# Expert weights as halves of the contraction, and another order of the high and low parts around the outputs

## The chip, the cores and the metric

The kernel runs on one core of one Trainium2 chip. The metric is the device time of one execution in microseconds. The kernel before took 2238.97 us (median of 3 runs, 2237.63 to 2241.27).

## What is computed

Two residual layers on 528 tokens of width 1024 (16 meta tokens and 512 real ones). Each layer has a mixer (not touched here) and then a routed mixture of 16 experts, each of which takes its own 66 tokens:

```python
aff = jax.nn.softmax((u @ w_router).astype(jnp.float32), axis=-1)
gate, idx = lax.top_k(jnp.swapaxes(aff, 1, 2), cap)          # cap = 66
xs = u[bidx, idx]
hdn = jax.nn.silu(jnp.einsum('becd,edf->becf', xs, w_gate)) * jnp.einsum('becd,edf->becf', xs, w_up)
ys = jnp.einsum('becf,efd->becd', hdn, w_down) * gate[..., None].astype(u.dtype)
return jnp.zeros_like(u).at[bidx, idx].add(ys)
```

Each expert has three float32 matrices of 1024 x 1024, 4 MiB each. 2 layers x 16 experts make 32 experts, and all of their weights come from device memory.

## The kernel before

**A product in three terms.** The float32 operands are split into a rounded high part and a low part, and a product is high x high + low x high + high x low. `high_part` (L568, ScalarE, a copy of 128x4096 into one of four buffers `wh`) makes the high part of a weight unit, and `low_part` (L576, VectorE, a subtraction in place in the ring slot) the low part. One matmul has 66 tokens as its stationary side, 128 rows of the contraction, and 512 weight columns as its moving side; all go through L147.

**Units.** An expert's weights come as six units of 2 MiB, one in each of six ring slots. Before, a unit is all 1024 rows by 512 columns: gate left, up left, gate right, up right, down left, down right (0 to 5). `stream_moe` (L186 to L195) issues one transfer for each unit on SyncE's queue, in that order, as soon as `ring_used` of the slot says that TensorE has done with the unit that lay in it. In memory a unit's rows are pieces of 2 KB.

**The order of TensorE** (`pe_body`, L520) for one expert: products 0, 1 and 2 (24 matmuls each: 8 blocks of the contraction by 3 terms), then four transposes of the left half of the hidden values (`turn_hidden(0)`, L538), product 3, the first half of the contraction of product 4, `turn_hidden(1)`, half of the next expert's tokens (`turn_xs`, L507), the first half of 5, the other half of the tokens, and the second halves of 4 and 5. That is 144 matmuls and 16 transposes. `w_hi` is waited for ahead of a product, `w_lo` ahead of its last term.

**ScalarE** (`act_body`, L595): high parts of units 2, 3, 4, 5 and of the next expert's 0 and 1, the two `silu` (L600, from a bank of PSUM), the high parts of the hidden values (`hidden_high`, L605) and of the tokens (`x_high`, L585). `high_part` 3 and 0, and 5 and 2, share one buffer `wh`, so each waits until TensorE has used the other (`BEFORE`, L364).

**VectorE** (`dve_body`, L632): the six low parts, the two products of silu and up (`hidden_values`, L637), `hidden_low` (L642), the tokens' copy and low part (L628, L593), and the two scaled outputs (L665). Before, the low part of unit 5 stands ahead of the second `hidden_values`.

**GpSimd** (`pool_body`, L675): gathers the next expert's tokens (L672) and adds the outputs to the residual by an indirect DMA (L684), which waits for both outputs.

Every queue is in order, written out by hand; experts 1 to 14 are a loop on each engine. In the loop, nothing holds the engines together but the semaphores.

## Time and profile before

| | |
|---|---|
| median of 3 runs | 2238.97 us |
| the profiled execution: its own time | 2238.25 us |
| its span, first to last instruction | 2236.1 us |
| PE busy in the span | 2010.3 us (90%) |
| DVE busy | 1492.5 us (67%) |
| ACT busy | 1051.6 us (47%) |
| DMA in the expert stretches, mean rate | about 370 GB/s |

PE is TensorE (PEld its weight loads), DVE VectorE, ACT ScalarE, POOL GpSimd, SP SyncE. The two expert stages run from 568 to 1138 us and from 1662 to 2228 us. A timeline row has start, duration, engine, line, operation and tiles; a duration runs until the last element is written, and the next instruction of an engine starts somewhat before that, so a sum over an engine is made from start to start.

### The profile page before, as it was taken

How to read it: one execution, taken by the hardware profiler on the slowest of the kernel's cores; microseconds unless marked ns; L12 is line 12 of the kernel's file. 1: busy time of each engine (PE TensorE's matmuls, PEld its weight loads, DVE VectorE, ACT ScalarE, POOL GpSimd, SP SyncE). 2: the span in 40 equal slices, each digit the busy share in tenths (PEclk: the TensorE clock that was granted, in tenths of full speed). 3: DMA queues.
4: the chain of work that ended last, by engine and by line, in shares of the span. 5: the costliest groups of instructions: out<-in, count | busy, mean ns of one | idle time of the engine just before them, and what ended most of it. 6: DMA issues, size and time to landing. Idle time of an engine off the chain costs nothing. (4 is left out here: it accounts for less than half of the span.)

```text
span 2236.1 us, 24355 instructions
## 1 busy us (share of the span) xinstructions
PE 2010.3 (90%) x9106; PEld 1294.9 (58%) x9106; DVE 1492.5 (67%) x1625; ACT 1051.6 (47%) x1005; POOL 485.7 (22%) x198
## 2 busy tenths in 40 slices
PE   6999998794899999999949997998939999999997
PEld 4777654563555555555526775665725555555554
DVE  4736165526788888888844433464288888888886
ACT  3431232301566666766632222342136666666663
POOL 1000010100133242433332201000012423334241
PEclk9999966895899999999979996578869999999999
DMA  5222200025699999999931224111349999999994
GB/s 164 76 76 78 106 8 13 1 77 191 232 363 374 368 370 373 366 378 365 372 122 38 76 76 142 47 57 49 143 164 337 369 374 368 373 369 371 370 368 154
DMA packets 250117, 487.38 MB, mean 218 GB/s; under 512 B 17060, under 2 KB 25764, under 8 KB 250056
## 3 DMA queue, kind: packets, MB, share of 16 engines
q1 hardware_dynamic: 227568, 444.72, 55.5%
q0 software_dynamic: 7168, 17.32, 3.5%
q10 hardware_dynamic: 15320, 24.53, 3.1%
q8 instruction: 39, 0.64, 0.1%
q14 instruction: 22, 0.18, 0.0%
HBM read 467.56 MB, written 17.30 MB: 217 GB/s over the span
## 5 line engine op out<-in xcount | busy, mean ns | idle before, releaser
L579 DVE TENSOR_TENSOR ring_r<-ring,arena_r 128x4096 fp32r<-128x4096 f32 x192 | 848.4, 4420 | 116.4 <-ACT arena_r L574 114.7
L147 PE MATMUL bank<-arena_r 128*66 128x512 f32 x3072 | 756.2, 396 | 2.9 <-DVE arena_r L593 2.9
L574 ACT ACTIVATE arena_r<-ring 128x4096 fp32r<-128x4096 f32 x192 | 692.2, 3623 | 132.2 <-PE bank L147 118.6
L147 PEld LDWEIGHTS bank<-arena_r 128*66 128x66 f32 x3072 | 414.9, 138 | 275.4 <-DVE arena_r L593 3.3
L147 PE MATMUL bank<-ring_r,arena_r 128*66 128x512 f32 (+2 forms) x2024 | 518.0, 397 | 16.7 <-DVEq L124 11.5
L147 PEld LDWEIGHTS bank<-ring_r,arena_r 128*66 128x66 f32 (+2 forms) x2024 | 292.6, 145 | 196.7 <-DVEq L124 11.9
L147 PE MATMUL bank<-ring_r 128*128 128x512 f32 x896 | 216.9, 394 | 0.0
L147 PEld LDWEIGHTS bank<-ring_r 128*128 128x128 f32 x896 | 166.2, 188 | 35.1
L684 POOL DMA_INDIRECT h_mid<-arena,small x16 | 79.6, 4973 | 350.5 <-DVE arena L665 350.5
L684 POOL DMA_INDIRECT out_h<-arena,small x16 | 75.5, 4720 | 354.4 <-DVE arena L665 354.4
L672 POOL DMA_INDIRECT arena<-h_normed,small x32 | 135.1, 4222 | 28.8 <-POOL small L669 27.7
L147 PE MATMUL bank<-ring_r,uT_r 128*128 128x512 f32 (+1 forms) x496 | 125.2, 395 | 0.0
L600 ACT ACTIVATE arena<-bank 66x512 f32<-66x512 f32 x64 | 38.1, 595 | 173.4 <-PE bank L147 173.4
L226 DVE TENSOR_TENSOR ring_r<-ring,ring_r 128x4096 fp32r<-128x4096 f32 x16 | 70.8, 4422 | 50.9 <-ACT ring_r L221 50.3
L147 PEld LDWEIGHTS bank<-ring_r,uT_r 128*128 128x128 f32 (+1 forms) x496 | 83.0, 167 | 31.9
L680 POOL COPY small<-small 66x1 uint32 (+1 forms) x32 | 92.1, 2880 | 37.6 <-DMA h_mid<-arena,small 20.6
L226 POOL TENSOR_TENSOR ring_r<-ring,ring_r 128x4096 fp32r<-128x4096 f32 x2 | 17.6, 8815 | 326.0 <-ACT ring_r L221 326.0
L270 ACT ACTIVATE arena<-arena 128x1024 f32<-128x1024 f32 (+1 forms) x20 | 21.2, 1060 | 142.1 <-DVE arena L1512 120.7
L221 ACT ACTIVATE ring_r<-ring 128x4096 fp32r<-128x4096 f32 x18 | 65.1, 3614 | 32.7 <-PEq L239 25.9
L1704 ACT ACTIVATE uT<-uT,small 128x256 f32<-128x256 f32 x64 | 32.5, 508 | 101.2 <-DVE small L1756 100.8
L585 ACT ACTIVATE arena_r<-arena 128x264 fp32r<-128x264 f32 x64 | 27.2, 425 | 92.7 <-DVE arena L628 92.7
L1512 DVE TENSOR_TENSOR arena<-bank,arena 128x512 f32<-128x512 f32 (+1 forms) x20 | 13.8, 690 | 81.4 <-PE bank L147 72.6
(270 smaller groups left out, 1880.0 us busy)
## 6 DMA issues: line engine op xcount, KB each, us to landing
ring<-in_expert_w_gate SPq DMA_DIRECT2D x64, 2048.0 KB, 12.9
ring<-in_expert_w_up SPq DMA_DIRECT2D x64, 2048.0 KB, 14.1
ring<-in_expert_w_down SPq DMA_DIRECT2D x64, 2048.0 KB, 11.2
ring<-in_even_w_in SPq DMA_DIRECT2D x8, 2048.0 KB, 9.3
ring<-in_odd_w_in SPq DMA_DIRECT2D x6, 2048.0 KB, 8.9
uT<-in_rpb_tiles ACTq DMA_DIRECT2D x16, 512.0 KB, 3.8
ring<-in_even_w_out SPq DMA_DIRECT2D x2, 2048.0 KB, 8.2
arena<-h_mid ACTq DMA_DIRECT2D x8, 512.0 KB, 5.3
```

Of the source, the lines that this page charges most:

```text
L147: ins = pe.matmul(ps, high(still[a_](k)), high(moving[b_](k)), start=start and first, stop=stop and last)
L221: act.activation(high(ring[:, h]), ring[:, s], ACT.Copy).then_inc(self.hi, 1)
L226: eng.tensor_tensor(high(ring[:, s]), ring[:, s], part(ring[:, h]), ALU.subtract).then_inc(self.lo, 1)
L270: act.activation(self.junk[0:n], H[0:n, t], ACT.Square, accum_out=self.ss[0:n, t:t + 1]).then_inc(self.sq, 1)
L574: act.activation(high(self.wh[self.HIGH_OF[j]]), ring[:, s], ACT.Copy).then_inc(self.w_hi, 1)
L579: dve.tensor_tensor(high(ring[:, s]), ring[:, s], part(self.wh[self.HIGH_OF[j]]), ALU.subtract).then_inc(self.w_lo, 1)
L585: act.activation(high(self.xTh[:, 4 * half:4 * half + 4]), self.xT[:, 4 * half:4 * half + 4], ACT.Copy).then_inc(self.x_hi, 1)
L600: act.activation(self.sg[:, half * BLK:half * BLK + BLK], bank[2 * half][0:CAP, :], ACT.Silu).then_inc(self.silu, 1)
L672: pool.indirect_dma_start(out=self.xs, out_offset=None, in_=self.normed, in_offset=bass.IndirectOffsetOnAxis(ap=self.idxg, axis=0)).then_i ...
L680: pool.tensor_copy(self.idxs, self.idx[:, bass.ds(e, 1)]).then_inc(self.idx_s, 1)
L684: pool.indirect_dma_start(out=self.resid, out_offset=bass.IndirectOffsetOnAxis(ap=self.idxs, axis=0), in_=self.y_sb, in_offset=None, compu ...
L1704: act.activation(self.P[u % 2], self.P[u % 2], ACT.Exp, bias=mn, scale=-1.0, accum_out=self.sum[:, g % 2, j:j + 1])
```

## The change

A unit becomes 512 rows by all 1024 columns (gate top, up top, gate bottom, up bottom, down top, down bottom), so that its rows in memory are pieces of 4 KB; the slot holds four blocks of the contraction by 1024 columns. Both halves of the columns are accumulated in two banks at once. TensorE hands the left half of "up" and of "down" on ahead of the unit's end (`up_first`, `down_first`). The transposes of the left hidden half stand in the middle of product 3, those of the right half a third into product 4. The scaled outputs move from VectorE to ScalarE, behind the next expert's high parts 0 and 1, and VectorE's low parts are in another order. Unused semaphores go.

```diff
         def stream_moe(sp, layer):
-            half = [0, 0, 1, 1, 0, 1]
+            rows = [0, 0, 1, 1, 0, 1]
...
-                    sp.dma_start(ring[:, s], w[bass.ds(e, 1), :, :, BLK * half[j]:BLK * (half[j] + 1)]
+                    sp.dma_start(full_rows(ring[:, s]), w[bass.ds(e, 1), :, 4 * rows[j]:4 * rows[j] + 4, :]
                                  .rearrange("e p k c -> p (e k) c")).then_inc(ring_in[s], 16)
...
+                def run(banks, lhs, j, rows, terms, halves_, ks=range(4)):
+                    for half in halves_:
+                        for a_, b_ in terms:
+                            w = weights(j, b_, half)
+                            for k in ks:
+                                ins = pe.matmul(bank[banks[half]][0:CAP, :], high(lhs[a_](4 * rows + k)), high(w(k)),
+                                                start=(rows == 0 and (a_, b_, k) == (0, 0, 0)),
+                                                stop=(rows == 1 and (a_, b_, k) == (0, 1, 3)))
+                    return ins
...
+                HIGHS, LOWS = ((0, 0), (1, 0)), ((0, 1),)
+                GATE, UP, DOWN = (0, 2), (1, 3), (4, 5)
+                pe.wait_ge(self.x_lo, self.nth(e, 2, 1))
...
+                whole(0)
+                run(GATE, x, 0, 0, HIGHS, (0, 1))
+                rest(0)
+                run(GATE, x, 0, 0, LOWS, (0, 1)).then_inc(used(0), 1)
...
-                turn_hidden(0)
-                product(3, x, 3).then_inc(used(3), 1)
-                pe.wait_ge(self.h_lo, self.nth(e, 2, 1))
+                whole(3)
+                run(UP, x, 3, 1, HIGHS, (0,))
+                rest(3)
+                run(UP, x, 3, 1, LOWS, (0,)).then_inc(self.up_first, 1)
+                run(UP, x, 3, 1, HIGHS, (1,))
+                turn_hidden(0)
+                run(UP, x, 3, 1, LOWS, (1,)).then_inc(used(3), 1)
+                pe.wait_ge(self.h_hi, self.nth(e, 2, 1))
                 self.freed(pe, self.y, e, 2)
-                product(4, hid, 4, range(4))
+                whole(4)
+                run(DOWN, hid, 4, 0, ((0, 0),), (0, 1))
                 turn_hidden(1)
                 if not last:
                     self.turn_xs(pe, e + 1, 0)
-                product(5, hid, 5, range(4))
+                pe.wait_ge(self.h_lo, self.nth(e, 2, 1))
+                run(DOWN, hid, 4, 0, ((1, 0),), (0, 1))
+                rest(4)
+                run(DOWN, hid, 4, 0, LOWS, (0, 1)).then_inc(used(4), 1)
+                whole(5)
+                pe.wait_ge(self.h_lo, self.nth(e, 2, 2))
+                run(DOWN, hid, 5, 1, HIGHS, (0,))
                 if not last:
                     self.turn_xs(pe, e + 1, 1)
-                pe.wait_ge(self.h_lo, self.nth(e, 2, 2))
-                product(4, hid, 4, range(4, KB)).then_inc(used(4), 1)
-                product(5, hid, 5, range(4, KB)).then_inc(used(5), 1)
+                rest(5)
+                run(DOWN, hid, 5, 1, LOWS, (0,)).then_inc(self.down_first, 1)
+                run(DOWN, hid, 5, 1, HIGHS + LOWS, (1,)).then_inc(used(5), 1)
...
                 self.high_part(act, e, 2)
-                silu(0)
                 self.high_part(act, e, 3)
                 self.high_part(act, e, 4)
+                silu(0)
                 silu(1)
+                self.high_part(act, e, 5)
                 hidden_high(0)
-                self.high_part(act, e, 5)
+                hidden_high(1)
                 if not last:
                     self.high_part(act, e + 1, 0)
-                hidden_high(1)
-                if not last:
                     self.x_high(act, e + 1, [0])
                     self.high_part(act, e + 1, 1)
+                out_rows(0)
+                out_rows(1)
+                if not last:
                     self.x_high(act, e + 1, [1])
...
                 self.low_part(dve, e, 2)
                 self.low_part(dve, e, 3)
+                self.low_part(dve, e, 4)
                 hidden_values(0)
-                self.low_part(dve, e, 4)
                 hidden_low(0)
-                self.low_part(dve, e, 5)
                 hidden_values(1)
                 hidden_low(1)
                 if not last:
                     self.xT_copy(dve, e + 1, [0])
+                self.low_part(dve, e, 5)
+                if not last:
+                    self.x_low(dve, e + 1, [0])
                     self.low_part(dve, e + 1, 0)
                     self.xT_copy(dve, e + 1, [1])
-                    self.x_low(dve, e + 1)
-                self.freed(dve, self.scattered, e, 16)
...
+                    self.x_low(dve, e + 1, [1])
+                    self.low_part(dve, e + 1, 1)
```

Both `silu` now wait for unit 2, the first `hidden_values` for `up_first`, and `out_rows` is a ScalarE copy with the gate as its scale, which waits for `down_first` (left half) or for unit 5 (right half).

## Rows read from the trace of the kernel before

**Rows 1.** The page, busy time of the two busiest engines over the span.

```profile
PE 2010.3 (90%) x9106; PEld 1294.9 (58%) x9106; DVE 1492.5 (67%) x1625; ACT 1051.6 (47%) x1005; POOL 485.7 (22%) x198
```

**Rows 2.** Busy time by stretch, one expert's period: us, engines, granted clock, DMA share, GB/s.

```profile
700.00:735.43 35.43, 34.47 (x162) 20.62 (x161) 31.02 (x17) 24.05 (x13) 12.69 (x4) 1.00 1.05 370
```

**Rows 3.** Waits over ten experts (700 to 1054.3 us): total us, times, longest.

```profile
ACT arena_r L574 <- PE bank L147: 41.0, 21, 2.5
DVE ring_r L579 <- ACT arena_r L574: 34.1, 21, 1.7
PEld bank L542 <- DVE arena L637: 14.4, 10, 1.4
```

**Rows 4.** Timeline of TensorE in one expert: start, duration, idle before in brackets.

```profile
1036.02 3.85 PE L147 MATMUL bank<-arena_r 128*66 128x512 f32 x16
...
1041.55 3.85 PE L147 MATMUL bank<-arena_r 128*66 128x512 f32 x16
...
1047.09 0.41 PE L542 MATMUL bank<-ident,arena 66*128 66x66 f32 x4
1047.30 3.88 PE L147 MATMUL bank<-arena_r 128*66 128x512 f32 x16
...
1054.72 1.10 PE L147 MATMUL bank<-ring_r,arena_r 128*66 128x512 f32 x4
1056.78 0.47 PE L542 MATMUL bank<-ident,arena 66*128 66x66 f32 x4 [0.97 <-DVE arena L637]
1057.08 0.41 PE L513 MATMUL bank<-ident,arena 66*128 66x66 f32 x4
```

**Rows 5.** Timeline of ScalarE and VectorE in the same expert.

```profile
1047.29 0.59 ACT L600 ACTIVATE arena<-bank 66x512 f32<-66x512 f32 x1 [3.45 <-PE bank L147]
...
1047.78 0.38 ACT L605 ACTIVATE arena_r<-bank 128x264 fp32r<-128x264 f32 x1
1048.05 3.63 ACT L574 ACTIVATE arena_r<-ring 128x4096 fp32r<-128x4096 f32 x1
...
1051.71 4.43 DVE L579 TENSOR_TENSOR ring_r<-ring,arena_r 128x4096 fp32r<-128x4096 f32 x1 [1.65 <-ACT arena_r L574]
...
1056.05 0.67 DVE L637 TENSOR_TENSOR arena<-arena,bank 66x512 f32<-66x512 f32 x1
...
1057.28 0.39 ACT L605 ACTIVATE arena_r<-bank 128x264 fp32r<-128x264 f32 x1 [0.52 <-PE bank L542]
...
1057.71 0.43 DVE L642 TENSOR_TENSOR arena_r<-bank,arena_r 128x264 fp32r<-128x264 f32 x1 [0.98 <-ACT arena_r L605]
1058.06 0.42 DVE L628 TENSOR_TENSOR arena<-bank,gcol 128x264 f32<-128x264 f32 x1
```

**Rows 6.** Groups of ScalarE by line and form: count, busy us, mean ns.

```profile
L600 ACT ACTIVATE arena<-bank 66x512 f32<-66x512 f32 x64 | 38.1, 595 | 173.4 <-PE bank L147 173.4
L1167 ACT ACTIVATE uT<-bank,arena 16x512 f32<-16x512 f32 x8 | 5.3, 662 | 0.0
```

**Rows 7.** Timeline of SyncE's queue: issues of weight transfers.

```profile
1000.93 0.37 SPq L194 DMA_DIRECT2D ring<-in_expert_w_gate  x1
...
1027.90 3.14 SPq L194 DMA_DIRECT2D ring<-in_expert_w_down  x2
1036.36 0.37 SPq L194 DMA_DIRECT2D ring<-in_expert_w_gate  x1
```

**Rows 8.** The tile "ring" over ten experts (700 to 1054 us): time to landing.

```profile
DMA to landing us min/median/max: 8.5/13.2/15.1
```

**Rows 9.** The DMA view of one expert's period (700 to 735.43 us).

```profile
DMA packets 6454, 13.10 MB, mean 370 GB/s; under 512 B 188, under 2 KB 188, under 8 KB 6454
q1 hardware_dynamic: 6230, 12.56, 98.1%
```

**Rows 10.** Stretches filled by one kind of transfer; the last two columns are DMA share and GB/s.

```profile
700.00:709.00 9.00, 8.04 (x44) 4.91 (x43) 8.02 (x7) 6.92 (x5) 0.00 (x0) 1.00 1.05 387
...
5.70:8.50 2.80, 0.00 (x0) 0.00 (x0) 0.00 (x0) 0.00 (x0) 0.00 (x0) 1.00 1.03 413
...
1547.00:1549.00 2.00, 2.00 (x8) 0.69 (x7) 0.00 (x0) 0.00 (x0) 0.00 (x0) 0.71 0.98 397
...
1153.80:1156.00 2.20, 0.00 (x0) 0.00 (x0) 0.00 (x0) 0.00 (x0) 0.00 (x0) 0.50 0.95 367
```

More of the change, by code:

```diff
@@ L362, in trunk @@
             hidden = [hidden0, hidden1]
+            up_first, down_first, y_due = sem("moe_up_first"), sem("moe_down_first"), sem("moe_y_due")
             HIGH_OF = [0, 1, 2, 0, 3, 2]
@@ L520, in pe_body, with weights, whole, rest @@
             def pe_body(self, pe, e, last):
-                def weights(j):
-                    s, _, _ = self.units(j)
-                    return (lambda k: self.wh[self.HIGH_OF[j]][:, k]), (lambda k: ring[:, s, k])
                 x = (lambda k: self.xTh[:, k]), (lambda k: self.xT[:, k])
                 hid = (lambda k: self.hTh[:, k]), (lambda k: self.hTl[:, k])
-                def product(b, lhs, j, ks=range(KB)):
+                def weights(j, part_, half):
+                    s, _, _ = self.units(j)
+                    w = full_rows(self.wh[self.HIGH_OF[j]] if part_ == 0 else ring[:, s])
+                    return lambda k: w[:, k, BLK * half:BLK * half + BLK]
+                def run(banks, lhs, j, rows, terms, halves_, ks=range(4)):
[7 more added lines that the diff above has]
+                    return ins
+                def whole(j):
                     pe.wait_ge(self.w_hi, self.nth(e, MOE_UNITS, j + 1))
-                    low = lambda: pe.wait_ge(self.w_lo, self.nth(e, MOE_UNITS, j + 1))
-                    return product3(pe, bank[b][0:CAP, :], lhs, weights(j), ks, ks[0] == 0, ks[-1] == KB - 1,
-                                    order=((0, 0), (1, 0), (0, 1)), before_last=low)
+                def rest(j):
+                    pe.wait_ge(self.w_lo, self.nth(e, MOE_UNITS, j + 1))
                 def used(j):
@@ L596, in silu @@
                 def silu(half):
-                    s, _, n = self.units(2 * half)
+                    s, _, n = self.units(2)
                     act.wait_ge(ring_used[s], e + n + 1)
@@ L633, in hidden_values @@
                 def hidden_values(half):
-                    s, _, n = self.units(2 * half + 1)
-                    dve.wait_ge(ring_used[s], e + n + 1)
+                    if half:
+                        s, _, n = self.units(3)
+                        dve.wait_ge(ring_used[s], e + n + 1)
+                    else:
+                        dve.wait_ge(self.up_first, self.nth(e, 1, 1))
                     dve.wait_ge(self.silu, self.nth(e, 2, half + 1))
```

37 lines of the change are left out of this document (23 added, 14 removed).

## Prediction

> **What bounds the kernel now.** The page's busy times come first: TensorE is busy for 90% of the span, VectorE for 67% [rows 1]. The stretches by window say where: in the expert stages one period is 35.43 us, TensorE is busy in 34.47 of it, at full clock, and the DMA engines' share is 1.05 [rows 2]. So two things are nearly full at once, and the waits have to tell which sets the period. They show no engine waiting for a transfer. ScalarE waits for TensorE, VectorE for ScalarE, and TensorE for one thing, VectorE's L637 (the product of silu and up), ten times in ten experts, 1.4 us each [rows 3]. The period is TensorE's work and that wait.
>
> From start to start, 24 matmuls take 1041.55 - 1036.02 = 5.53 us, 0.2305 each, and four transposes 0.21 us. Ahead of the second group of hidden transposes the last four matmuls start at 1054.72 and would be done issuing at 1055.64, but the transposes start at 1056.78, 1.14 us later; then they take 0.30 us in place of 0.21 [rows 4]. The stall costs 1.23 us in each expert. Its cause stands in VectorE's rows: L579 there (the low part of unit 5, waiting for ScalarE's high part) runs 1051.71 to 1056.05 from start to start, and L637 has to queue behind it though silu and up were ready long before [rows 5]. Without it the period is 35.43 - 1.23 = 34.20 us. Checked from below: 144 x 0.2305 + 4 x 0.21 = 34.03.
>
> **Part 1: TensorE's order.** As many matmuls of the same form, as many transposes; I cost the new loop of halves, the two banks open at once and the wider slot view at nothing. The stationary side (66 tokens) changes as often as before. What is left is whether a new wait appears. I lay the new order out from t = 0 at unit 0 with the steps of rows 4: unit 1 at 5.5, unit 2 at 11.1, unit 3 at 16.6, its left half given up at 19.4, first transposes at 21.2, unit 4 at 22.4, second transposes at 24.2, tokens at 24.4, unit 4's second term at 24.6, unit 5 at 28.3, tokens at 30.2, the left low term at 30.4, end at 34.1.
>
> **Part 2: ScalarE and VectorE against that.** Steps from start to start, from rows 5: silu 0.49, hidden high 0.27 to 0.39, low part 4.34, hidden product 0.68, the small VectorE ones 0.35 (1057.71 to 1058.06); a high part 3.51 to 3.63. A finished product reaches ScalarE 0.20 after TensorE's next start, transposes 0.50 after their own start [rows 4, 5].
> - silu 0 and 1 start at 16.8, high 5 at 17.8 to 21.3; first hidden high at 21.7 to 22.1. TensorE asks for it at 22.4: slack 0.3.
> - hidden product left: up is there at 19.6, done 20.3, asked for at 21.2. Right: unit 3 is done at 22.6, product done at 23.2, asked for at 24.2: slack 1.0. This is the wait that cost 1.23; in its place no low part is queued ahead of it, since low 5 now comes after.
> - second hidden high 24.7, low 25.1, token copy 25.5, low 5 from 25.8 to 30.24. TensorE wants it at 30.4: slack 0.1, the tightest point, and so the thing that is late next.
> - VectorE then runs on: low of the tokens, low 0 from 30.5 (done 34.9, asked for at 37.8), tokens, a wait of 0.5 for the second token high part, low 1 to 40.5 (asked for at 43.3), low 2 to 44.9 (48.8), low 3 to 49.2 (52.5), low 4 to 53.5. The next left hidden product is due at 53.8. VectorE's whole loop has 0.2 us to spare there and 0.9 more before TensorE would stand still.
> - ScalarE: high 0 from 25.0, token high 28.5, high 1 to 32.3, left output 32.3, right output 34.3 to 34.8, second token high 35.3, high 2 from 35.6 (asked for at 45.2), high 3 when unit 0 is used, 39.8 (asked for at 50.8). The outputs are new on this engine. No row shows them there; the nearest are silu of the same 66x512 from a bank, 595 ns, and a copy from a bank with a scale per partition, 662 ns [rows 6]. I take 0.6; at 0.66 nothing moves, as VectorE, not the output, sets the second token high. VectorE drops 2 x 0.74 us. What queues behind the outputs' waits is that token high and high 2 to 4, all with at least 9 us.
> - GpSimd: the scatter waits for both outputs at 34.9, some 0.8 us after the last product, as before; the gather queued behind it and the transposes of its tokens both stay where they were to within 3 us, and no wait for the gather stands in the stage [rows 3].
>
> The sum for this part: 32 stalls of 1.23 us leave, 39.4 us. Against it the points with 0.1 to 0.3 us of slack: between 0 and 0.4 us per expert; I take 0.05, 1.6 us, since the steps come from rows of the same engines under the same load. The first product of each stage waits for half of the tokens only; I leave that out. 2238.25 - 39.4 + 1.6 = 2200.5.
>
> **Part 3: the transfers.** This decides whether the 39 us can be had. One period moves 13.10 MB in 6454 packets, and the weights' queue alone holds the DMA engines for 98.1% [rows 9]; when only weights flow, it is 387 GB/s [rows 10]. 12.58 MB at 387 is 32.5 us, so gather and scatter cost the rest, 35.43 - 32.5 = 2.9. At 34.20 us a period the weights need 12.58 MB / (34.20 - 2.9) us = 402 GB/s. With 2 KB pieces in a filled queue they would not have it. What the change does to the rate no row shows for this stage. The nearest rows for rows of 4 KB: the input tiles at the start, four transfers queued, 413; the residual's load at 1547, 397, with a share of 0.98, so not quite filled; the same kind of load at 1154, 367, share 0.95, likewise [rows 10]. I take the first as nearest (inputs, several queued, engines full): 12.58 / 0.413 + 2.9 = 33.4 us, below 34.20, so TensorE still sets the period. The ends 367 and 413 both stay for the range.
>
> The issue times help. Before, units 4 and 5 are given up only at the end, 27 us after unit 0, the two issues within some 3 us (1000.93, then two from 1027.90) [rows 7]; now the six are spread evenly, at 5.7, 11.3, 16.8, 22.6, 28.6 and 34.3. A transfer lands 13.2 us after its issue, 15.1 at most [rows 8]. The new spans from issue to use are 19.3, 17.5, 18.7, 17.2, 14.7 and 17.7 us; the 14.7 (unit 4, whose high part now stands ahead of silu) is the shortest.
>
> What the Trainium skill says here is a rule that speaks for less. DMA: Bandwidth & Descriptors, "Why small descriptors are slow", has a fixed overhead of about 3 cycles for each packet beside its 32-byte beats: 67 cycles for 2 KB, 131 for 4 KB, so only 2.2% more, 396 GB/s, a period of 34.7 us, and an estimated time of 2215 us. By that rule the saving from the pieces is too small to keep TensorE the bound; the 413 of the trace, 6.7% over 387, speaks against it.
>
> **The rivals.**
> - *The transfers become the bound, partly.* At the 397 of the row at 1547 the period is 12.58 / 0.397 + 2.9 = 34.6 us, the gain 32 x 0.8 = 26 us, 2212 us. For: the DMA share is already 1.05. Against: that row's engines weren't quite filled. It would show as ScalarE waiting for a ring transfer ahead of high 4.
> - *The rate stays at 387.* The bytes and not the pieces limit it; the queue, full now, can't go under 35.4 us, the stall moves from TensorE's L542 to the high parts, and the time stays at 2237 to 2240. For: the period and the queue agree to a per cent today.
> - *A wait takes the place of the one removed.* Low 5 (slack 0.1) or the first hidden high (0.3) comes late by about 1 us, if a step costs more than in rows 5: 32 x 1.0 gives back 32 us, 2232 us.
> - *Slower: rows of 4 KB flow slower than 387.* If the expert's weights went at the 367 of the load at 1154, the period is 12.58 / 0.367 + 2.9 = 37.2, 32 x 1.8 = 57 us more, 2295 us; it decides from any rate below 387. Against: that row was a short load with a ramp at both ends.
>
> **How the numbers follow.** Forecast 2200 us, chance 0.58, own range 2195 to 2205 (0 to 0.2 us of new waits per expert). Transfers partly the bound, 2205 to 2226: 0.20. The same rate, about 2238: 0.06. A new wait of 0.8 us or more, 2226 to 2236: 0.08. Slower: 0.08. The profiled execution lies 0.7 us below the median, which is within the rounding. For 8 in 10 the range takes the first two whole and a little of the new wait: 2194 to 2228. A change under 0.2% (4.5 us) can't be told from none by this measurement. Faster by more: 0.58 + 0.20 + most of 0.08 = 0.85; within: 0.07; slower: 0.08.
>
> **What would show it.** Right: the period by window 34.2 to 34.3 us; no wait of L542 for L637, or under 0.1 us; the weights' rate in a stretch without gather 400 or more, landing times at or below 13 us; packets fewer, some 3,400 an expert; outputs on ScalarE at 0.6 us; TensorE busy for all but 0.1 us of a period. Wrong: waits of ScalarE L574 that end with a ring transfer, DMA share still 1.05 with a rate of 387 to 397 (the second and third case); TensorE waiting at its weights for VectorE's L579 or ScalarE's L605 (the fourth). The forecast fails above all if 4 KB pieces don't reach 402 GB/s.

## The result and the profile after

| | before | after |
|---|---|---|
| median | 2238.79 us | 2173.1 us of 4 (2190.17, 2191.04, 2153.83, 2156.03) |
| profiled execution, span | 2238.25, 2236.1 us | 2190.17, 2188.1 us |
| ratio after to before | | 0.9631, 95% interval 0.9612 to 0.965 |

Both kernels have two levels of time: in the comparisons of the runs below, 21 of 64 executions of before lay at 2201 to 2210 us, 41 at 2235 to 2255 and two between them (2226 and 2230), and 7 of 11 executions of after at 2154 to 2160, the others at 2190 to 2202. The ratio above sets after's lower level against before's upper one and is too good. Like against like it is 2155 / 2207 = 0.977 (52 us) at the lower level and 2190.5 / 2238.5 = 0.979 (48 us) at the upper. The two profiled executions are both of the upper level, and the stages are compared in them first. Stage lengths below are read from the timelines: the first product's first matmul of a layer's experts, and the start of the last scatter.

| us | first product of layer 0 starts | experts, layer 0 | from there to layer 1's experts | experts, layer 1 | both expert stages |
|---|---|---|---|---|---|
| before (2238.25) | 568.07 | 570.0 | 520.0 | 569.5 | 1139.5 |
| after (2190.17) | 564.77 | 549.5 | 515.7 | 549.5 | 1098.9 |

So 40.6 of the 48.1 us are gained in the expert stages, 3.3 ahead of them and 4.3 between them.

The page's busy times of after, the counterpart of [rows 1]:

```profile
PE 2000.3 (91%) x9106; PEld 1293.6 (59%) x9106; DVE 1451.5 (66%) x1561; ACT 1087.8 (50%) x1069; POOL 492.5 (23%) x198
```

The stretches by window, columns as in [rows 2]: one period, and a stretch filled by weights alone, which answers to [rows 10]:

```profile
700.00:734.20 34.20, 34.20 (x162) 20.66 (x161) 29.81 (x15) 25.21 (x15) 12.27 (x4) 1.00 1.02 377
...
724.00:734.00 10.00, 10.00 (x56) 6.33 (x55) 6.99 (x7) 7.09 (x6) 0.00 (x0) 1.00 1.03 410
```

TensorE is busy in all of a period; before, 0.96 us of each were idle. Weights alone flow at 410 GB/s where they flowed at 387. The waits over ten experts, 700 to 1040 us, have no row of TensorE at all, and none that ends with a transfer; [rows 3] had TensorE's 14.4 us for the product of silu and up:

```profile
ACT arena L642 <- PE bank L539: 38.1, 10, 3.8
...
ACT arena_r L616 <- PE bank L539: 6.8, 10, 0.7
```

The timeline of TensorE (L539 are the products, L557 the hidden transposes, L517 those of the tokens), the place of the stall in [rows 4] and the place that was to be late next:

```profile
737.24 3.82 PE L539 MATMUL bank<-arena_r 128*66 128x512 f32 x16
...
759.57 2.02 PE L539 MATMUL bank<-arena_r 128*66 128x512 f32 x8
761.43 0.41 PE L557 MATMUL bank<-ident,arena 66*128 66x66 f32 x4
761.68 0.41 PE L517 MATMUL bank<-ident,arena 66*128 66x66 f32 x4
...
767.47 0.41 PE L517 MATMUL bank<-ident,arena 66*128 66x66 f32 x4
767.69 1.10 PE L539 MATMUL bank<-ring_r,arena_r 128*66 128x512 f32 x4
```

The same expert on ScalarE and VectorE, as [rows 5]: the two silu and the two scaled outputs, then the right hidden product and unit 5's low part:

```profile
753.95 1.08 ACT L642 ACTIVATE arena<-bank 66x512 f32<-66x512 f32 x2 [3.81 <-PE bank L539]
...
769.52 0.67 ACT L659 ACTIVATE arena<-bank,small 66x512 f32<-66x512 f32 x1
771.69 0.69 ACT L659 ACTIVATE arena<-bank,small 66x512 f32<-66x512 f32 x1 [1.50 <-PE bank L539]
```

```profile
759.86 0.68 DVE L695 TENSOR_TENSOR arena<-arena,bank 66x512 f32<-66x512 f32 x1 [0.17 <-PE bank L539]
...
762.99 4.42 DVE L621 TENSOR_TENSOR ring_r<-ring,arena_r 128x4096 fp32r<-128x4096 f32 x1
```

The right hidden product no longer has a low part ahead of it: it starts 0.17 us after its bank is ready, and the transposes follow the matmuls without a gap. Unit 5's low part is over by 767.4, TensorE's first matmul with it starts at 767.69.

The transfers of one period, as [rows 9] (columns of the queue: packets, MB, share), and the time to landing, as [rows 8]; an expert takes half as many packets as before:

```profile
DMA packets 3331, 12.90 MB, mean 377 GB/s; under 512 B 183, under 2 KB 183, under 8 KB 3331
...
q1 hardware_dynamic: 3107, 12.35, 94.7%
```

```profile
DMA to landing us min/median/max: 9.2/11.0/13.1
```

SyncE's queue, as [rows 7]: the first gate half of each expert is issued every 34.15 us, and the six issues are spread over the period.

```profile
708.92 0.37 SPq L197 DMA_DIRECT2D ring<-in_expert_w_gate  x1
...
731.65 6.16 SPq L197 DMA_DIRECT2D ring<-in_expert_w_down  x2
743.06 0.37 SPq L197 DMA_DIRECT2D ring<-in_expert_w_gate  x1
```

### The profile page after: what moved, and what is told of

It is laid out like the page before. It is cut to its first block and busy times, and to the rows that moved or that the text cites. A ratio compares the mean times of both kernels' runs of the same rounds, so it can differ in the third digit from the quotient of the medians.

```text
span 2188.1 us, 24434 instructions
## 1 busy us (share of the span) xinstructions
PE 2000.3 (91%) x9106; PEld 1293.6 (59%) x9106; DVE 1451.5 (66%) x1561; ACT 1087.8 (50%) x1069; POOL 492.5 (23%) x198
## 5 line engine op out<-in xcount | busy, mean ns | idle before, releaser
L539 PE MATMUL bank<-arena_r 128*66 128x512 f32 x3072 | 758.7, 394 | 1.7 <-DVE arena_r L635 1.7
L539 PEld LDWEIGHTS bank<-arena_r 128*66 128x66 f32 x3072 | 418.0, 137 | 286.0 <-issue 3.1
L539 PE MATMUL bank<-ring_r,arena_r 128*66 128x512 f32 x1536 | 396.8, 394 | 0.0
L539 PEld LDWEIGHTS bank<-ring_r,arena_r 128*66 128x66 f32 x1536 | 204.9, 137 | 132.2 <-DVE ring_r L621 0.4
L146 PEld LDWEIGHTS bank<-ring_r 128*128 128x128 f32 x896 | 166.0, 188 | 35.4
L146 PE MATMUL bank<-ring_r,arena_r 128*128 128x512 f32 (+1 forms) x488 | 122.5, 412 | 16.7 <-DVEq L123 11.5
L725 POOL DMA_INDIRECT arena<-h_normed,small x32 | 130.0, 4063 | 28.9 <-POOL small L722 27.9
L737 POOL DMA_INDIRECT out_h<-arena,small x16 | 58.2, 3635 | 320.6 <-ACT arena L659 320.6
L722 POOL COPY small<-small 66x1 uint32 (+1 forms) x32 | 98.6, 3082 | 88.7 <-DVEq L123 78.4
L146 PEld LDWEIGHTS bank<-ring_r,arena_r 128*128 128x128 f32 (+1 forms) x488 | 83.0, 172 | 52.9 <-DVEq L123 12.0
L737 POOL DMA_INDIRECT h_mid<-arena,small x16 | 24.1, 1508 | 354.7 <-ACT arena L659 354.7
L700 DVE TENSOR_TENSOR arena_r<-bank,arena_r 128x264 fp32r<-128x264 f32 x64 | 27.7, 433 | 112.6 <-ACT arena_r L647 112.6
L733 POOL COPY small<-small 66x1 uint32 (+1 forms) x32 | 98.7, 3086 | 14.9 <-DMA out_h<-arena,small 7.6
L642 ACT ACTIVATE arena<-bank 66x512 f32<-66x512 f32 x64 | 34.5, 589 | 120.4 <-PE bank L539 120.4
## 6 DMA issues: line engine op xcount, KB each, us to landing
ring<-in_expert_w_up SPq DMA_DIRECT2D x64, 2048.0 KB, 11.5
```

The costliest lines, as they stand in the source:

```text
L146: ins = pe.matmul(ps, high(still[a_](k)), high(moving[b_](k)), start=start and first, stop=stop and last)
L539: ins = pe.matmul(bank[banks[half]][0:CAP, :], high(lhs[a_](4 * rows + k)), high(w(k)), start=(rows == 0 and (a_, b_, k) == (0, 0, 0)), st ...
L642: act.activation(self.sg[:, half * BLK:half * BLK + BLK], bank[2 * half][0:CAP, :], ACT.Silu).then_inc(self.silu, 1)
L700: dve.tensor_tensor(high(self.hTl[:, 4 * half:4 * half + 4]), bank[6][:, 0:4 * CAP].rearrange("p (k c) -> p k c", k=4), part(self.hTh[:, 4 ...
L722: pool.tensor_copy(self.idxg, self.idx[:, bass.ds(e, 1)]).then_inc(self.idx_g, 1)
L725: pool.indirect_dma_start(out=self.xs, out_offset=None, in_=self.normed, in_offset=bass.IndirectOffsetOnAxis(ap=self.idxg, axis=0)).then_i ...
```

## The experiments

In all of them the question is what each part of the change is worth, and where the rest of the difference comes from. The table has every run's median and, from its profiled execution, the two stages that matter.

| run | median us (lowest to highest) | ratio to before, interval | both expert stages | between them |
|---|---|---|---|---|
| e1_after | 2155.35 (2153.86 to 2201.51) | 0.9675, 0.9586 to 0.9764 | 1099.2 | 483.0 |
| e2_pieces_2kb | 2189.58 (2176.5 to 2224.55) | 0.9812, 0.9712 to 0.9911 | 1117.4 | 527.2 |
| e3_before_low5_later | 2216.71 (2193.63 to 2242.87) | 0.9916, 0.9855 to 0.9978 | 1131.1 | 531.2 |
| e4_outputs_on_vector | 2365.18 (2359.22 to 2371.15) | 1.0615, 1.0515 to 1.0715 | 1304.7 | 486.5 |
| e5_scatter_later | 2195.77 (2193.83 to 2207.46) | 0.985, 0.9773 to 0.9927 | 1107.5 | 513.2 |
| e6_outputs_vector_wait | 2391.32 (2367.89 to 2400.79) | 1.0739, 1.0659 to 1.0818 | 1305.9 | 486.3 |
| e7_before_pieces_4kb | 2235.25 (2232.05 to 2237.79) | 1.0013, 0.9975 to 1.0051 | 1140.0 | 520.3 |
| e8_low5_later_pieces_4kb | 2246.96 (2208.84 to 2257.22) | none | 1149.5 | 517.8 |
| e9_filled_gap | 2168.58 (2156.13 to 2179.09) | 0.9839, 0.9759 to 0.9919 | 1099.1 | 488.2 |
| e10_vector_waits_for_scatter | 2186.7 (2165.67 to 2197.38) | 0.99, 0.9848 to 0.9952 | 1103.3 | 507.4 |
| e11_before_filled_gap | 2204.52 (2201.24 to 2228.51, and one of 3949.44) | 1.0009, 0.9963 to 1.0054 | 1141.5 | 487.4 |
| e12_gap_filled_once | 2172.27 (2151.71 to 2182.07) | 0.9844, 0.9796 to 0.9892 | 1100.3 | 491.3 |
| e13_before_gap_filled_once | 2220.29 (2197.57 to 2230.15) | 1.0063, 1.0011 to 1.0115 | 1141.5 | 480.2 |

Where the engines' orders in the expert stages are the same, these stages repeat to within 2 us (after, e1, e9, e12: 1098.9, 1099.2, 1099.1, 1100.3; before, e11, e13: 1139.5, 1141.5, 1141.5). The column beside them doesn't. So verdicts on the change rest on the expert stages, not on the medians.

### The kernel after again

> The changed kernel itself, once more, for a trace of an execution near 2155 us beside the one at 2190 us. The period of an expert was 34.15 us in the latter, so the expert stages explain 40.6 of its 48 us. If the expert stages are where the other 35 us lie, the period in the faster execution is 33.1 us (35 / 32 less). If they lie in the mixer stages (theory: TensorE's granted clock in them), the period is 34.15 us again and a mixer stage is about 35 us shorter at a higher granted clock.

Four of six executions lie at 2154 to 2155.5 us, two at 2190.79 and 2201.51. The profiled one is of the lower level (2154.42), and it can be laid beside the first profile of the same kernel. The expert stages agree (1099.2 and 1098.9); the stage between them takes 483.0 in place of 515.7. The first product of layer 0 also starts 3.4 us earlier (561.41 us), so these two places hold the 35.8 us between the two executions. TensorE by window in the long one, first of the earlier execution (2190.17), then of this one (columns: length, busy and matmuls, granted clock, DMA share, GB/s):

```profile
1334.00:1354.00 20.00, 9.29 (x27) 0.50 0.88 281
1354.00:1374.00 20.00, 20.00 (x64) 0.50 0.28 88
1374.00:1394.00 20.00, 20.00 (x67) 0.50 0.15 48
1394.00:1434.00 40.00, 40.00 (x122) 0.50 0.13 40
1434.00:1454.00 20.00, 20.00 (x73) 0.62 0.18 53
1454.00:1474.00 20.00, 20.00 (x116) 1.00 0.26 79
```

```profile
1334.00:1354.00 20.00, 11.31 (x32) 0.50 0.87 294
1354.00:1374.00 20.00, 20.00 (x68) 0.55 0.26 70
1374.00:1394.00 20.00, 20.00 (x116) 1.00 0.21 58
1394.00:1434.00 40.00, 40.00 (x222) 1.00 0.25 79
```

This is layer 1's attention. Ahead of its loop TensorE stands idle twice, for 2.8 us and for 10.7 us. Its timeline in the execution of 2190.17 us:

```profile
1331.87 1.05 PE L1908 MATMUL bank<-small,arena 128*128 128x32 f32 x8 [2.79 <-DVE small L1787]
1332.85 1.12 PE L1917 MATMUL bank<-arena 64*128 64x256 f32 x4
1344.71 0.48 PE L1952 MATMUL bank<-ident,uT 128*128 128x128 f32 x1 [10.74 <-ACT uT L1759]
```

By windows of 1 us the granted clock is 0.50, the level of 1.2 GHz, from 1333.0 us on: it falls behind the short gap and 1 us before the long one begins. In e1 it falls in the same place, at 1331.1, with the long gap from 1331.8. There it is back at 1.00 from 1372 us, in the other execution only from 1449, though TensorE is busy without a break from 1345 on. In 40 us it does 222 matmuls at one level and 122 at the other.

The other traces go with this. Where no filler is put in, the clock stays at 0.50 there for 41 us in e1, e4 and e6 (483.0 to 486.5 us between the expert stages), for 92 in e10 (507.4), for 116 in before, after, e5, e7 and e8 (513.2 to 520.3) and for 140 in e2 and e3 (527.2 and 531.2). So most of the difference between the two levels comes from here, and there are more than two lengths. Why a stretch lasts as long as it does, no run shows.

### Pieces of 2 KB again

```diff
-            rows = [0, 0, 1, 1, 0, 1]
+            half = [0, 0, 1, 1, 0, 1]
-                    sp.dma_start(full_rows(ring[:, s]), w[bass.ds(e, 1), :, 4 * rows[j]:4 * rows[j] + 4, :]
+                    sp.dma_start(ring[:, s], w[bass.ds(e, 1), :, :, BLK * half[j]:BLK * (half[j] + 1)]
```

The weights come in the shape of before; the work on them is that of after, on data in the wrong order.

> The changed kernel with the transfers of before: each unit all 1024 rows by 512 columns in pieces of 2 KB; the order of all engines stays as changed. The weights' layout in the slots no longer fits the products, so the experts' outputs aren't the reference's; the work and its amount are the same. Theory of the prediction: at 387 GB/s the queue can't serve a period of 34.2 us (it needs 402), so ScalarE begins to wait for the ring and the period is 35.0 to 35.4 us, 27 to 40 us more than the changed kernel. Rival: the pieces don't matter, the queue still serves 34.15 us, and the time is that of the changed kernel within 5 us.

The rate falls back to 387 and a transfer takes 18.4 us to land. ScalarE now waits for the down weights, in the waits from 700 to 1050 us; the window below it is one filled by weights:

```profile
ACT arena_r L616 <- DMA ring<-in_expert_w_down: 36.5, 17, 3.3
```

```profile
904.00:908.00 4.00, 4.00 (x25) 2.58 (x24) 2.16 (x4) 2.40 (x2) 0.00 (x0) 1.00 1.05 387
```

The issues of the first gate half are 34.1 to 34.2 us apart up to the one at 815.24 us, and 34.7 to 35.9 from there on, 35.4 in the mean. The ring's head start carries the first experts of a stage; then the stream sets the period, at the 35.4 us that the prediction had for a rate of 387. Both expert stages take 18.5 us more than after's. So the larger pieces are worth 18 us here, and the other 22 of the 41 come from the order. How the 22 divide over the order's parts (units of half the contraction, handing halves on early, the places of the transposes and low parts) no run shows.

### The kernel before with pieces of 4 KB, and with unit 5's low part later

```diff
-                    sp.dma_start(ring[:, s], w[bass.ds(e, 1), :, :, BLK * half[j]:BLK * (half[j] + 1)]
+                    whole_rows = ring[:, s].rearrange("p k c -> p (k c)").rearrange("p (k c) -> p k c", c=D)
+                    sp.dma_start(whole_rows, w[bass.ds(e, 1), :, 4 * half[j]:4 * half[j] + 4, :]
```

Here too the data stand in another order than the products want them in.

> The kernel before with the transfers of the change alone: each unit 512 rows by 1024 columns in pieces of 4 KB, the order of the engines as before. The layout in the slots doesn't fit the products, so the experts' outputs aren't the reference's. Theory: the period stays 35.43 us, since TensorE's wait for VectorE sets it and no engine waits for the ring; landing times fall from 13.2 to under 12 us, and only the stage ahead of layer 0's experts is some 2.5 us shorter. Rival: faster transfers are a share of the gain by themselves; the expert stages get 10 us or more shorter.

The expert stages stay at 1140.0 us: a faster stream alone is worth nothing there, since TensorE's stall and not the queue sets the period. The transfer's median landing falls from 13.2 to 12.2 us, where under 12 was expected. The pieces are worth nothing without the order, and the order only 22 of its 41 us without the pieces.

The next kernel takes one line out of the order, the one that removes the cause of the stall, and moves it on VectorE:

```diff
-                self.low_part(dve, e, 5)
                 hidden_values(1)
                 hidden_low(1)
+                self.low_part(dve, e, 5)
```

> The kernel before with one line moved: the low part of unit 5 stands behind the second product of silu and up, no longer ahead of it. Theory: the low part queued there is the cause of the 1.23 us stall; L542 no longer waits, TensorE then waits about 0.3 us for low part 5, and the period is 34.5 us: 30 us less in the expert stages. Rival: the stream of 2 KB pieces is full and holds the period at 35.0 to 35.4, gain 0 to 14 us.

TensorE's wait for the hidden product is gone, as in after, but the expert stages gain only 8.4 us. Periods are 34.5 us in some experts and 35.3 to 35.9 in the others, and TensorE has a wait that before didn't have, `PE bank L513 <- DMA arena<-h_normed,small: 7.3, 6, 1.5`: the gathered tokens come late in six of some ten experts. GpSimd's timeline over two experts (L684 is the scatter, L669 the copy of the indices, L672 the gather):

```profile
717.70 4.83 POOL L684 DMA_INDIRECT h_mid<-arena,small  x1 [21.23 <-DVE arena L665]
722.03 4.02 POOL L669 COPY small<-small 66x1 uint32 x1
726.94 4.86 POOL L672 DMA_INDIRECT arena<-h_normed,small  x1 [0.89 <-POOL small L669]
...
752.21 4.85 POOL L684 DMA_INDIRECT h_mid<-arena,small  x1 [20.21 <-DVE arena L665]
756.56 0.70 POOL L669 COPY small<-small 66x1 uint32 x1
758.15 4.41 POOL L672 DMA_INDIRECT arena<-h_normed,small  x1 [0.89 <-POOL small L669]
```

A copy of 66 numbers takes 4.02 us in one expert and 0.70 in the next. In the first a low part of VectorE runs beside it (721.58, 4.43 us); in the second the next low part starts only at 757.28. The third kernel has both, the moved line and the pieces of 4 KB:

> The kernel before with low part 5 behind the second product of silu and up (period 35.1 us on average, with waits for the gather) and with the 4 KB pieces as well; the layout doesn't fit the products, so the outputs aren't the reference's. Theory: the 2 KB stream was what held that kernel; with 4 KB pieces its period is 34.5 us, the two expert stages together some 28 us shorter than before. Rival: the gather is late there because of GpSimd's place against VectorE's low parts, not because of the stream; the period stays at 35.0 or above.

It is slower than the moved line alone: 1149.5 us for the expert stages, periods of 34.4 to 38.8 us, and a longer wait for the gathered tokens (9.6 us in 5 waits, 2.6 at most). So it isn't the stream that holds the moved line back. The timelines point to where GpSimd's instructions fall against VectorE's low parts; no run moves them alone in this kernel.

### The scaled outputs back on VectorE

```diff
-                out_rows(0)
-                out_rows(1)
...
+                dve.wait_ge(self.down_first, self.nth(e, 1, 1))
+                self.freed(dve, self.scattered, e, 16)
+                out_rows_v(0)
+                s, _, n = self.units(5)
+                dve.wait_ge(ring_used[s], e + n + 1)
+                out_rows_v(1)
                 if not last:
                     self.x_low(dve, e + 1, [1])
                     self.low_part(dve, e + 1, 1)
```

> The changed kernel with the scaled outputs on VectorE again, ahead of the second low part of the tokens. Theory: VectorE has 0.2 us to spare before the left hidden product and 0.9 more before TensorE stands still, the outputs cost it 0.85 us net of its wait, so the period grows by 0 to 0.1 us (0 to 3 us in all). Rival: moving the outputs to ScalarE is needed for the gain; the period grows by 0.7 us or more, 22 us in all.

This was my largest miss among the experiments. Two instructions of 0.74 us change engines and the period goes from 34.2 to some 41 us, the expert stages from 1099 to 1304.7. The timelines of GpSimd (the scatter) and of VectorE (its low parts) in one expert of this kernel, and TensorE's row of the waits from 700 to 1040 us:

```profile
689.05 18.18 POOL L746 DMA_INDIRECT h_mid<-arena,small  x1 [15.89 <-DVE arena L703]
```

```profile
688.43 17.42 DVE L621 TENSOR_TENSOR ring_r<-ring,arena_r 128x4096 fp32r<-128x4096 f32 x4
```

```profile
PE bank L517 <- DMA arena<-h_normed,small: 41.0, 8, 5.4
```

The scatter's instruction starts 0.62 us behind the first of four low parts that run without a gap, and ends 1.38 us after the last. The gather behind it starts only then (708.32), and TensorE waits 5.1 us in each expert for its tokens, 5.4 at most. The wait costs more than its own length: behind it the granted clock is 0.50 for 3 us or more (0.74 in 716 to 718 us, 0.50 in 718 to 720), and the next eight matmuls take 3.29 us from start to start in place of 1.86. Together that is 6.5 of the 6.9 us by which the period grows. In the kernel after, the scatter starts with the run of low parts (739.11 against 739.10 us) and takes 1.50 us.

The Trainium skill has this as a rule of the memory's ports (SBUF — State Buffer, "SBUF: two separate sides"): VectorE and GpSimd share a pair of ports that one holds for a whole instruction, and an instruction of VectorE with two inputs from SBUF, as the low part is, keeps out one of GpSimd that reads SBUF. The traces agree in kind: a scatter that starts inside a low part ends 1.4 us after the end of a low part, and it takes 1.50 us when it starts with one.

Three runs ask what exactly keeps it out. The first leaves the outputs on ScalarE and makes GpSimd late by eight empty increments of a semaphore of its own:

```diff
                 pool.sem_inc(self.sent, 1)
+                for _ in range(8):
+                    pool.sem_inc(self.lag, 1)
```

> The changed kernel with eight empty semaphore increments on GpSimd between its wait for the outputs and the scatter, about half a microsecond. In the changed kernel the scatter's instruction starts at 773.26 us, the same hundredth as VectorE's run of four low parts (17.5 us without a gap), and takes 1.5 us; with the outputs on VectorE it started 0.6 us into that run and took 18.2 us. Theory: GpSimd can't go on while VectorE's run lasts; started 0.5 us later it takes 17 to 18 us, the gather behind it is late, the period is 40 to 41 us and the time about 2360 us. Rival: the 18 us had another cause in the outputs' move; the scatter stays at 1.5 to 5 us and the period at 34.2.

The scatter starts 0.63 us behind VectorE's run (740.80 against 740.17 us), as in the run before, but takes 5.17 us: it gets in after the first of the four low parts. The period stays at 34.15 us; being kept out for 4 us fits in the gather's slack. Layer 1's stage is 7 us longer, nearly all in one early expert, where TensorE waits for the tokens once (3.0 us), the clock is 0.50 behind that wait (1694 to 1698 us) and the first gate halves are issued 40.2 us apart. So being 0.6 us late alone doesn't make the wait of 18 us, and the theory is refuted.

The second and third keep the outputs on VectorE and have it wait before its run:

```diff
                 if not last:
                     self.x_low(dve, e + 1, [1])
+                    dve.wait_ge(self.sent, self.nth(e, 2, 3))
                     self.low_part(dve, e + 1, 1)
```

> The kernel with the outputs on VectorE (41 us a period), and ahead of the last low part of its body a wait of VectorE until GpSimd has come to the scatter. Theory: that lets GpSimd in before the run of low parts, the scatter takes 1.5 to 5 us, the gather is in time, and the period is 34.2 to 35.0 us though VectorE still carries the outputs and a wait of about 0.9 us. Rival: VectorE's extra 1.5 us of work and waits are the cost; the period stays over 38 us.

GpSimd gives that count ahead of its scatter, and it came too early: the scatter still starts 0.62 us behind the run (773.64 against 773.02 us) and takes 18.17. This run says nothing on the cause. The third waits for a count that GpSimd gives behind the scatter:

```diff
+                    dve.wait_ge(gone, self.nth(e, 1, 1))
                     self.low_part(dve, e + 1, 1)
...
                                         in_=self.y_sb, in_offset=None, compute_op=ALU.add).then_inc(self.scattered, 16)
+                pool.sem_inc(gone, 1)
```

> The kernel after with the scaled outputs on VectorE, and VectorE now waits, ahead of its run of low parts, for a count that GpSimd gives once its scatter instruction is done. Theory (the period of 41 us with the outputs on VectorE comes from GpSimd's scatter, and the gather behind it, standing locked out while VectorE runs four low parts back to back): the scatter takes about 1.5 us, no wait of TensorE for the gathered tokens is left, VectorE loses 2 x 0.74 us and some 2.5 us of waiting in each period, so the period is 35 to 38 us and the time 2190 to 2290 us. Rival (the outputs on VectorE cost it another way, by the order of its queue alone): the period stays at 40 us or more and the time above 2340 us.

The timelines of GpSimd (the scatter) and of VectorE (its run of low parts) in one expert:

```profile
740.92 5.68 POOL L747 DMA_INDIRECT h_mid<-arena,small  x1 [16.97 <-DVE arena L703]
```

```profile
740.80 17.43 DVE L621 TENSOR_TENSOR ring_r<-ring,arena_r 128x4096 fp32r<-128x4096 f32 x4 [0.43 <-POOLq L749]
```

With one wait and one count, the period falls from 41 to 34.3 us (the first gate halves are issued at 709.38, 743.80, 778.03 and 812.15 us); the expert stages take 1103.3 us, 4 more than after's. TensorE no longer waits for the tokens. So the outputs on VectorE don't cost the 200 us by the work that they add to its queue; a scatter that waits out all four low parts does. The scatter takes 5.68 us and not the 1.5 expected: it starts 0.12 us behind the run and is still kept out by one low part. Why it waits out all four in e4 and e6 and only one in e5 and e10 these runs don't settle, nor whether e10's wait on VectorE or its count on GpSimd is what helps, as no run has one without the other.

### The clock in layer 1's attention

If idle time makes the clock fall, work in its place should keep it. Matmuls on columns of a bank that nobody reads go ahead of the attention loop; in e9 and e11 (the kernel before) 90 of them, in e12 and e13 (the kernel before) 42:

```diff
                 scores(0)
                 scores(1)
+                for _ in range(90):
+                    pe.matmul(bank[3][:, 256:384], ident[:, :], ident[:, :], start=True, stop=True)
                 for u in range(self.UNITS):
```

> The kernel after, with 90 matmuls of 128 columns on unused columns of a bank put ahead of the loop over layer 1's attention units, where TensorE stands idle for 10.7 us and after which its granted clock is 0.50 for 30 us in some executions and for 130 us in others. Theory (the idle time makes the clock fall, and the clock alone makes the executions differ): with the gap filled the clock of the windows behind it stays 1.00, mixer 1 takes 483 us or a little less in each execution, all executions lie within 5 us of each other at 2150 to 2156 us. Rival (the clock falls for another reason, such as the whole stretch being thin in work): the clock still falls to 0.50, the filler then takes 19 us in place of 10 and the executions lie at 2160 and 2198 us.

> The kernel before with the same 90 matmuls in the same place. Theory: the granted clock stays at 1.00 behind the gap and every execution lies near the lower of the two levels seen for this kernel, 2203 to 2209 us; together with the kernel after so filled, the difference is then that of the expert stages and of the few us ahead of them, 48 to 53 us. Rival: the clock falls all the same and the executions lie at 2215 and 2248 us.

The 90 took 21.5 us where 10.7 were to be filled. TensorE's windows in e9, further on in the loop:

```profile
1420.00:1440.00 20.00, 20.00 (x110) 1.00 0.27 79
1440.00:1460.00 20.00, 20.00 (x86) 0.74 0.19 54
```

The clock still falls ahead of the filler, but is 0.50 for only about 3 us (1334 to 1337) and then 1.00 up to 1449.8 us. There it falls again, with TensorE busy without a break since 1358.8, and stays at 0.50 for 31 us. The upper level is gone: e9 has 2156 to 2179, e11 2201 to 2210, two at 2228 and one of 3949.44 that has no explanation. For the kernel before that is a gain (median 2204.52 against 2237.3), for the kernel after it isn't: 2168.58 against 2156.0, the median of all 11 executions of after, as the filler makes the stage 5 us longer than in e1. The two medians with filler lie 35.9 us apart, not 48 to 53.

> The kernel after with 42 filling matmuls in the place of 90. The 90 ran at full clock for 21.5 us, 0.238 each, where 10.7 us were to be filled, so half of them, 10.0 us, should fit the gap without moving the attention loop. Theory (idle time ahead of the loop makes the clock fall, and only that makes the executions differ): the granted clock stays 1.00 there, the filler costs nothing, mixer 1 takes 470 to 480 us, and the executions lie at 2140 to 2150 us, close together. Rival (the chip grants only so much full clock in this stretch, whatever is filled in): the clock falls to 0.50 later in mixer 1, as it did at 1455 us with 90, and the median stays at 2155 to 2175 us.

> The kernel before with 42 filling matmuls. Theory: clock 1.00, mixer 1 at 475 to 485 us, executions at 2190 to 2202 us, and 48 to 53 us above the kernel after so filled, of which 41 us in the expert stages. Rival: the clock falls later in mixer 1 and the median stays at 2202 to 2240 us.

With a filler of the gap's length (10.7 us) the rivals are right: the clock falls later in the stage, and the medians are 2172.27 and 2220.29 us, 48.0 apart. TensorE's windows in e12:

```profile
1340.00:1360.00 20.00, 19.42 (x138) 1.00 0.86 294
1360.00:1380.00 20.00, 16.88 (x53) 0.60 0.27 69
1380.00:1400.00 20.00, 20.00 (x67) 0.55 0.20 54
...
1460.00:1480.00 20.00, 18.62 (x77) 0.76 0.06 21
```

Here too the clock is 0.50 for about 3 us as the filler begins (1337 to 1340). It falls again at 1364, in a gap of 3.12 us that ends at 1364.55, and once more at 1459.8 with no gap since. Five of six executions lie at 2169 to 2182 us, between the two levels of after.

So the theory fails in both its parts. The gap of 10.7 us doesn't make the clock fall, which happens before it and happens with the gap filled; and in e9 and e12 the clock falls without any gap ahead. What the filler does is shorten the first stretch at 0.50 from 41 us or more to about 3. What keeps the clock up through the stage was not found, and no kernel here has a lower median than after's.

The pairs give one more thing, the change measured with the same filler in both kernels: expert stages 1141.5 - 1100.3 = 41.2 us (e13, e12) and 1141.5 - 1099.1 = 42.4 us (e11, e9).

## Why the prediction missed

The forecast was 2200 us with a range of 2194 to 2228; the median is 2173.1, below the low end. The step that failed is the one under the sum: everything outside the expert stages was carried over from one execution of before, its change put at nothing, with no width. That held three terms: 3.3 us ahead of layer 0's experts, 4.3 us between the two expert stages, and the length of a stretch at half clock in layer 1's attention, by which executions of one kernel differ by 33 us.

**Part 1, the stall: right, in mechanism and size.** 34.20 us a period were worked out, 34.15 are measured; the two expert stages gained 40.6 us where 39.4 were to leave (32 x 1.28 = 41.0 by the measured periods), and 41.2 and 42.4 in the filled pairs. Counted from the unit 0 that starts at 737.24, the layout holds throughout: silu at 16.7 (16.8 worked out), the left hidden product at 19.6 (19.6), the right at 22.6 (22.6), the second transposes at 24.2 (24.2), unit 5's low part from 25.75 (25.8) to 30.1 or 30.2 (30.24), tokens at 30.2 (30.2).

**The tight points: right place, no cost.** The 1.6 us taken for new waits were 0. TensorE's matmul with unit 5's low part starts at 30.45, 0.3 us after that part is over, and has no wait on it.

**Part 2, the outputs on ScalarE: right that it does no harm, wrong in size and in what matters.** They take 0.682 us in the median, above the 0.6 taken and the bound of 0.66; nothing moved, as VectorE sets what comes next. But the line on GpSimd, that scatter and gather stay within 3 us, was true for a reason that the prediction didn't have, and so by luck: with the outputs on ScalarE the scatter happens to start with VectorE's run of low parts. With the outputs on VectorE the same kernel takes 2365 us (e4), as the scatter waits out all four; a rival of that kind was not named. The slower rival that was named, 4 KB rows slower than 387 GB/s, had nothing in it.

**Part 3, the transfers: right.** 413 GB/s were taken and 410 measured; of the condition that the weights need 402, e2 shows the other side: at 387 the period is 35.4 us once the head start is used up. There the price was overrated: 18.5 us over both stages and not the 39 that the rival's "stays at 2237 to 2240" stands for, because the first seven or eight periods of a stage still take 34.2. The measured rate rose by 410 / 387 = 6%, and the input tiles' row was a good guide. Landing at most 13.1 us (13 forecast), 3331 packets (3,400). The trace doesn't agree with what was worked out from the Trainium skill (DMA: Bandwidth & Descriptors, "Why small descriptors are slow"), 2.2% more (2.3 by its own cycles) and 396 GB/s.

**The terms left out.** Ahead of layer 0's experts 3.3 us were gained. There ScalarE's queue issues the stores of the tokens behind weights already in flight. With 2 KB pieces the issues take it until 529.60 us, and VectorE waits for its next step; with 4 KB pieces that is over in time. The waits of VectorE in that stretch, before, then after:

```profile
DVE arena L450 <- ACT arena L430: 3.0, 1, 3.0
```

```profile
DVE arena L454 <- ACT arena L434: 0.5, 1, 0.5
```

That is 2.5 us, and the two crossed runs agree: e2, the kernel after with 2 KB pieces, has the wait back (4.4 us), e7, the kernel before with 4 KB pieces, has 0.5 us as after has. The first product, which now needs half of the tokens only, starts 0.6 us earlier (TensorE's wait there 1.4 and 0.9). The start of that product scatters by some 5 us over the runs, 565.2 to 570.2 in kernels with 2 KB pieces and 561.4 to 566.9 in those with 4 KB, 568.4 and 564.8 in the mean: 3.6 us, less than that scatter, so a single pair of executions can't show the size. This effect of the pieces on another queue could have been looked for before: ScalarE's idle time of 17.7 us behind its own issues stood in the trace.

Of the 4.3 us between the two expert stages 0.6 is again the first product, and 3.6 is layer 0's last scatter. The next layer waits for that scatter before it loads the residual. The scatter and the load's issue, before, then after:

```profile
1138.08 5.10 POOL L684 DMA_INDIRECT h_mid<-arena,small  x1 [17.48 <-DVE arena L665]
...
1149.81 2.25 ACTq L1936 DMA_DIRECT2D arena<-h_mid  x5
```

```profile
1114.24 1.50 POOL L737 DMA_INDIRECT h_mid<-arena,small  x1 [24.83 <-ACT arena L659]
...
1122.39 2.25 ACTq L1989 DMA_DIRECT2D arena<-h_mid  x5
```

In before a low part of VectorE starts ahead of the scatter (1137.39 us, 4.43 long), and the load follows 11.7 us behind the scatter's start; in after the low part starts only at 1116.88, and the load follows 8.2 us behind. All 15 traces go with this: 8.0 to 8.4 us where the scatter takes 1.50, 11.5 to 12.1 where it takes 4.8 to 5.1. So GpSimd's place beside VectorE is worth 3.6 us here too, and the prediction had nothing for it.

**The levels.** Even on before's own upper level the change gives 2190, 4 us below the range: with the left-out 7.6 us not gained it would have been inside. The other 17 us of the miss are put down to the clock in layer 1's attention, as e1's trace shows it: two of the four executions were at the lower level, 36 us below, and a median of four then lies between. How many fall on which level is chance as far as these runs show. Three executions of before, all at the upper level, gave no hint of it, though the trace showed the granted clock at 0.50 in a stretch in which TensorE is fully busy. A range that let this stretch come out either way would, with the 33 us that e1 shows, have reached down to about 2160.

## What to carry to other kernels

Lay a new order out instruction by instruction from the old trace's steps; here that held to 0.1 us over 34. Then check two things that such a layout doesn't have: which long VectorE instructions each GpSimd instruction runs beside, as a scatter that waited out four of them and not one cost 7 us a period, and which other queues issue transfers while the changed ones are in flight. Where a profile shows TensorE fully busy at half its clock, the length of that stretch may not be a constant of the kernel, as it wasn't here: compare stages, not totals, and let the range hold both levels.

## What the runs showed that was not expected

- Two executions of one kernel differ by 33 us in layer 1's attention: granted clock 0.50 for some 100 us with TensorE fully busy, or back at 1.00 after some 30. In e9 it falls to 0.50 after 91 us in which TensorE was busy without a break.
- GpSimd's scatter takes 1.50 us when it starts with VectorE's low part, 4.8 to 5.7 us when one low part keeps it out, and 18.2 when four in a row do; a copy of 66 numbers 0.70 or 4.02 us.
- A filled queue moves the weights at 387 GB/s in pieces of 2 KB and at 410 in pieces of 4 KB.
